# Twenty channel-mixer steps ahead of a chunk's first score, and query stores issued by the scalar engine

**Trace summary.** How to read it: one execution, slowest core, us unless ns; L and a number is a source line. 1 busy time by engine, 2 the same in 40 slices (tenths; PEclk the granted TensorE clock), 3 DMA queues, 4 the chain that set the end, 5 groups by cost and what they waited for, 6 DMA issues and landing times.

```text
span 4407.0 us, 81413 instructions; the slowest of 8 cores (4388.4 to 4407.0 us)
## 1 busy us (share of the span) xinstructions
PE 4039.1 (92%) x27080; PEld 1959.5 (44%) x27080; DVE 2136.1 (48%) x3939; ACT 1634.0 (37%) x2116; POOL 1115.4 (25%) x1102
## 2 busy tenths in 40 slices
PE   3758989999999999989999998999999999998988
PEld 1324444444444444445444444444444444444544
DVE  2343454544545355453646446364454536445354
ACT  1324144363323425246232424526332342534620
POOL 4343132211313222131222213222132322213110
PEclk7779999999999999999999999999999999999999
DMA  9888753735556274552746455273464637455243
GB/s 187 181 184 173 229 172 97 222 108 168 183 165 196 91 231 128 166 171 82 222 135 218 151 175 172 82 229 118 158 190 151 210 99 220 131 165 174 87 159 116
DMA packets 390049, 715.54 MB, mean 162 GB/s; under 512 B 42000, under 2 KB 95376, under 8 KB 389648
## 3 DMA queue, kind: packets, MB, share of 16 engines
q1 hardware_dynamic: 299808, 559.68, 40.2%
q0 software_dynamic: 37856, 56.00, 8.0%
q10 hardware_dynamic: 51984, 94.66, 6.5%
HBM read 662.36 MB, written 97.26 MB: 172 GB/s over the span
## 4 chain that ended last, share of the span: by engine, by line
PE 72%; DVE 8%; SPq 6%; DMA 6%; issue 4%; POOL 2%; ACT 1%; DVEq 0%; ACTq 0%; POOLq 0%
PE bpair L804 25%; PE bpair L815 14%; PE bpair L605 11%; PE bpair L641 8%; PE bpair L656 6%; PE bpair L769 5%; SPq L1299 4%; PE bpair L783 4%; DMA Qa<-qd 3%; SPq L1319 2%; DVE H L948 1%; DVE lnst L936 1%; DMA wbf<-w 1%; DVE H L1112 1%; DMA w<-wall 1%
## 5 line engine op out<-in xcount | busy, mean ns | idle before, releaser
L873 ACT ACTIVATE pt<-bpair 128x1024 bf16<-128x1024 f32 x1012 | 1034.0, 1024 | 1056.1 <-PE bpair L641 1052.5
L804 PE MATMUL bpair<-hT,w 128*128 128x512 bf16 x5632 | 1377.5, 386 | 1.2 <-ACT hT L892 1.2
L605 PE MATMUL bpair<-xT,w 128*128 128x512 bf16 x3712 | 838.4, 381 | 39.9 <-DMA w<-wall 24.6
L804 PEld LDWEIGHTS bpair<-hT,w 128*128 128x128 bf16 x5632 | 517.5, 99 | 657.1 <-issue 130.6
L1213 POOL TENSOR_SCALAR_AFFINE_SELECT pt<-pt 128x1024 bf16<-128x1024 bf16 x364 | 397.1, 1093 | 1241.7 <-ACT pt L873 1241.5
L815 PE MATMUL bpair<-w,act 128*128 128x512 bf16 x2816 | 653.4, 380 | 3.0 <-DMA w<-wall 3.0
L1123 DVE SCALAR_TENSOR_TENSOR tm<-sg,bpair 128x512 f32<-128x512 f32 x352 | 241.9, 687 | 714.5 <-ACT sg L899 713.1
L605 PEld LDWEIGHTS bpair<-xT,w 128*128 128x128 bf16 x3712 | 360.9, 98 | 493.7 <-issue 71.6
L656 PEld LDWEIGHTS bpair<-V,pt 128*128 128x128 bf16 x7584 | 358.5, 99 | 275.1 <-issue 69.0
L880 ACT ACTIVATE sg<-bpair 128x512 f32<-128x512 f32 x256 | 152.8, 597 | 745.6 <-PE bpair L605 745.6
L656 PE MATMUL bpair<-V,pt 128*128 128x65 bf16 x7584 | 390.7, 195 | 41.0 <-POOL pt L1213 28.4
(11 more groups left out here) (110 smaller groups left out, 3254.5 us busy)
## 6 DMA issues: line engine op xcount, KB each, us to landing
w<-wbf SPq DMA_DIRECT2D x1582, 256.0 KB, 4.5
w<-wbf ACTq DMA_DIRECT2D x238, 256.0 KB, 5.0
H<-x SPq DMA_DIRECT2D x64, 512.0 KB, 5.8
out<-H SPq DMA_DIRECT2D x64, 512.0 KB, 4.1
w<-wall POOLq DMA_DIRECT2D x123, 256.0 KB, 11.0
wbf<-w ACTq DMA_DIRECT2D x123, 256.0 KB, 7.2
qd<-ro SPq DMA_DIRECT2D x160, 128.0 KB
xT<-xt POOLq DMA_DIRECT2D x16, 1024.0 KB, 12.6
```

Source lines behind the costliest of these rows:

```text
L605: mm = t.matmul(k.bank[b], w[:, j * 128:(j + 1) * 128], k.xT[:, j, :], start=j == 0, stop=j == 7)
L804: mm = t.matmul(k.bank[b], w[:, j * 128:(j + 1) * 128], k.hT[:, j, :], start=j == 0, stop=j == 7)
L873: a.activation(out=k.pt[u % 4][:], in_=k.pair[e % 2][:], func=AF.Exp, scale=0.125).then_inc(*s["exp"].tick(u))
```

**Old kernel.**

| | before |
|---|---|
| median of 3 runs | 4405.15 us (4403.16 to 4406.62) |
| profiled execution's own time | 4408.04 us |
| its span, slowest core | 4407.0 us (cores: 4388.4 to 4407.0) |
| TensorE matmul busy | 4039.1 us, 92% of the span |
| VectorE busy | 2136.1 us, 48% |
| ScalarE busy | 1634.0 us, 37% |
| GpSimd busy | 1115.4 us, 25% |
| DMA | 715.54 MB, mean 162 GB/s |
| chain that ended last | PE 72%, DVE 8%, SyncE's issuing 6%, DMA 6%, issue 4% |

**Reference program.**

```python
def token_mixer(u, w_in, sinks, ...):
    z = u @ w_in
    qa, ka, va, qn, kc, vc, ksl, vsl, kw, vw, g_nsa, g_merge = jnp.split(z, cuts, axis=-1)
    qa = rope(heads_q(qa, A_KV_HEADS, A_REP), pos)
    ka = rope(heads_kv(ka, A_KV_HEADS), pos)
    oa = banded_attention(qa, ka, heads_kv(va, A_KV_HEADS), A_WINDOW, sinks.reshape(A_KV_HEADS, A_REP))
    qn = heads_q(qn, B_KV_HEADS, B_REP)
    qn_rot = rope(qn, pos)
    kcmp = compress(heads_kv(kc, B_KV_HEADS), ...)
    vcmp = compress(heads_kv(vc, B_KV_HEADS), ...)
    o_cmp, p_cmp = compressed_attention(qn, kcmp, vcmp)
    idx = select_blocks(p_cmp)
    o_slc = selected_attention(qn_rot, ..., idx)
    o_win = banded_attention(qn_rot, ..., B_WINDOW, None)
    ...
    y = gm[:, :, 0] * (oa @ w_proj_a) + gm[:, :, 1] * (ob @ w_proj_b)
    return y @ w_out

def reference(x, ...):
    for l in range(DEPTH):
        m = token_mixer(x, ...)
        h = layer_norm(ALPHA * x + m, ln1_g[l], ln1_b[l])
        f = (jax.nn.silu(h @ w_gate[l]) * (h @ w_up[l])) @ w_down[l]
        x = layer_norm(ALPHA * h + f, ln2_g[l], ln2_b[l])
    return x
```

**Patch.** Twenty instead of eight channel-mixer steps are put ahead of a chunk's first unit; their gate-and-up pairs 0 to 3 use bank pairs 6, 4, 2, 0. The first compressed unit stands before the third window tile of mixer A. Ends of mixer A's tiles count double when the rest of the steps is spread. ScalarE issues the stores of `zq`, each half after its own eviction; SyncE's `w6` and `w7` go.

```diff
-    out = band("a", q0, 1) + band("a", q0 + 1, 1) + band("a", q0 + 2, 1) + [("c", q0, 0, True, True)] + band("a", q0 + 3, 1)
+    out = band("a", q0, 1) + band("a", q0 + 1, 1) + [("c", q0, 0, True, True)] + band("a", q0 + 2, 1) + band("a", q0 + 3, 1)
...
-        b = 2 * (hc % 4) if alone else (4 if hc == 1 else 6)
+        b = 2 * (hc % 4) if alone else 6 - 2 * hc if hc < 4 else 6
...
-        st += [("s" + k, c, int(i)) for k, i in ("w0", "w1", "w6", "w2", "w7", "w3", "r0", "r1", "w4", "r6", "r2", "r7", "r3", "w5", "r4", "r5")]
+        st += [("s" + k, c, int(i)) for k, i in ("w0", "w1", "w2", "w3", "r0", "r1", "w4", "r6", "r2", "r7", "r3", "w5", "r4", "r5")]
...
-            heavy[x + 3] = 2 if kind == "c" and qt >= 8 else 1
+            heavy[x + 3] = 2 if kind == "a" or kind == "c" and qt >= 8 else 1
...
-        fi = min(len(fill), 8)
+        first = 20
+        fi = min(len(fill), first)
...
-            while fill and fi < 8 + share * m // total:
+            while fill and fi < first + share * m // total:
...
                 a.copy(out=k.zq[g][:, h, :], in_=k.bank[st[4 + h]]).then_inc(*s["qev"].tick((c, g, h)))
+                act.wait_ge(s["qev"], (c, g, h))
+                d = k.qd[6 + g].rearrange("p c -> (p c)").rearrange("(h p r t) -> h r p t", h=2, p=32, r=4)
+                a.dma_start(out=d[h], in_=k.zq[g][:, h, :]).then_inc(s["wr%d" % (6 + g)].sem, 16)
+            s["wr%d" % (6 + g)].mark(c, 32)
...
-            if i >= 6:
-                sp.wait_ge(s["qev"], (c, i - 6, 1))
-                src = k.zq[i - 6]
-            else:
-                sp.wait_ge(s["ro"], 6 * c + i)
-                src = k.ro[(6 * c + i) % 3]
+            sp.wait_ge(s["ro"], 6 * c + i)
+            src = k.ro[(6 * c + i) % 3]
```

**After the run.** The kernel needs nearly the same time, 0.25% more.

The change was forecast to bring 112 us and brought none. Against runs of the kernel before taken beside it, the new kernel takes 1.0025 times as long, with a 95% interval of 1.0013 to 1.0037: about 11 us more. The four undisturbed executions took 4412.2, 4415.7, 4415.8 and 4419.0 us. Some executions of every kernel here had the cores of one or both dies at a lower granted clock; they are left out, and on one of the chips used for the experiments the second die was a little low throughout, so experiments are compared with the kernel before on the same chip, and all rows are of core 3.

The account below looks back on a forecast made before the run. TensorE was taken to bound the kernel. 9.5 + 2.5 - 3 - 1 - 0.5 = 7.5 us per chunk, 112 us over 15 chunks, gave 4293 us, with 4245 to 4375 us holding it 8 times in 10.

Parts of the forecast that it names:

- The moved steps cover the wait for the queries, 9.5 us per chunk: At a chunk's first score: twelve moved steps, 48 matmuls, 10.6 us, fill TensorE's wait; 9.5 us off each of 15 chunks.
- The twenty steps use up the prefetched weights, and the wait for the next ones costs 3 us per chunk: Behind the first score: all ten prefetched weight blocks are used up, so the next step waits about 3 us.
- 4 us sooner: In SyncE's order: without two stores of unrotated queries, it reaches the next weight loads about 4 us sooner.
- the 4 to 5 us assumed: For the next weight loads: a block lands some 4 to 5 us after its issue.
- The clock is regained, 2.5 us per chunk: In and behind the old wait, clock 0.75 and 0.88: TensorE kept busy regains most of the loss, 2.5 us per chunk.
- ScalarE's four issues cost 1 us per chunk: In the twenty steps: ScalarE's four issues delay its evictions, and so the steps, by about 1 us.
- Thinner filling costs 0.5 us: In the attention: thinner filling, with the moved steps gone from there, costs 0.5 us per chunk.
- The way to the slower side that was named: ScalarE's issues hold up projections 6 us, weight wait 8 us, clock low: about 4440 us; slower by over 0.2%: 0.08.

**Why the prediction was wrong.**

The main cause: twenty steps ahead of the first score use all ten weight blocks that are in the ring by then, and the next loads stand in SyncE's order behind every store and read-back of the queries. TensorE waited 95.0 us for those weights, a mean of 6.8 us in each of 14 chunks, where it had waited 9.3 us for the window queries. With four of the loads issued ahead of the last store and read-backs, and nothing else changed, that wait was 1.4 us and the ratio to the kernel before 0.9802 instead of 1.0025. The same early loads in the kernel before, without the twelve moved steps, brought nothing: 4415.7 and 4421.5 us beside 4410.0 to 4414.9.

Point by point:

- **The moved steps cover the wait for the queries, 9.5 us per chunk.** Right. Before, that wait was 9.3 us in a usual chunk; it was left in 2 of 16 chunks, 27.5 us of 177.3.
- **The twenty steps use up the prefetched weights, and the wait for the next ones costs 3 us per chunk.** This is the term that failed first. The wait was foreseen with its mechanism, but it measured 6.8 us. The forecast let SyncE reach the loads 4 us sooner, since two stores had left its order. Counted from the first matmul of the compression, which stands ahead of the twenty steps, it got there after 21.2 us instead of 22.1 (1388.50 - 1367.34, 1396.69 - 1374.61), 0.9 us sooner, and 1.4 us sooner in the mean of chunks 2 to 14 (21.4 instead of 22.8). The block then landed 4.8 us after its load began, within the 4 to 5 us assumed. The stores that left did show at first: in the mean the first read-back went out 3.3 us sooner. But the order behind it waits for data to land more than for a turn, and the last store went out only 1.3 us sooner. In the chunk read it was issued at 1377.60, and the last read-back behind it was through at 1388.41. The Trainium skill, Perfetto Trace Analysis, section "DMA Instruction — HWDGE (DVE, Sync)", says of the last descriptor, which signals only after the write is confirmed, that this can take surprisingly long when the target is HBM. The trace agrees as far as the delay goes: 9.5 us from the end of that store's issue (1378.89) to the end of the read-back that waited for it. Which part of it is the confirmation, it does not show.
- **The clock is regained, 2.5 us per chunk.** Wrong, and by the same step: it took for granted that TensorE would not stop. It still stopped for over 6 us, the granted clock was 0.73 over the 8.5 us from the first score on, and in the 8 us behind the second score of chunks 2 to 14 the lower clock took 1.4 us per chunk instead of 0.6. With four loads issued earlier the clock was 1.00 through the same stretches. The term was also too large. It was read from one chunk, which lost 1.7 us in the 8 us behind its second score (0.79), where the mean chunk lost 0.6; with the 1.2 us lost in the 2.4 us before that score (0.50), I estimate 1.8 us per chunk that could be regained. The two terms hang together: a wait shortened from 9.3 to 6.8 us gives back 2.5 us, a wait taken away gives the clock besides. The Trainium skill, TensorE: Matmul & The Clock Gate, section "HAM oscillation — how this bites in real kernels", describes this pattern, a stop for a DMA that makes each next burst start slow. The trace agrees: four matmuls took 1.87 us behind the stop and 1.04 us where there was none.
- **ScalarE's four issues cost 1 us per chunk.** Mis-sized: 2.1 us between the merge and the next compression. ScalarE issued each store in 0.53 us, and the two weight loads behind the last one took 2.53 us instead of 0.81 in the chunk read (2.2 instead of 0.9 in the mean), so that its next eviction began late and the transposes waited for its casts of H (`hbf`), 38.2 us in all instead of 14.2. With the stores back on SyncE this stretch was 82.8 us again, but the weight wait grew from 95.0 to 109.9 us. The stores alone, in the kernel before, gave 1.0024: the small loss with which the whole change ended is of that size.
- **Thinner filling costs 0.5 us.** Mis-sized: the stretch from the second score to the merge shrank by 8.1 us where 10.5 us of work had left it, 2.4 us short. 0.9 us of that are more waits (59.3 instead of 46.9 us over 14 chunks), 0.8 us the longer dip of the clock just counted; the rest was not followed, and the new order of units was never run alone.

The sum had 9.5 + 2.5 - 3 - 1 - 0.5 = 7.5 us per chunk. Measured were 9.3 - 6.8 = 2.5 us less wait at the chunk's start, nothing from the clock, 2.1 us lost to the stores and 2.4 us in the attention: 2.0 us slower by these rounded parts, 1.2 us slower by the chunks' means, where parts overlap and small ones are missing. The range's upper end of 4375 us supposed that at least a quarter of the expected gain would stay. The way to the slower side that was named had the right two parts, each too large: ScalarE's stores at 6 us, measured 2.1, and the wait for weights at 8 us, measured 6.8. That the loss came out so near to nothing is a balance of these terms and was not foreseen.

**What to carry to other kernels.**

When work is pulled in front of a wait, ask what that work itself uses up, and when the engine that refills it gets its turn: here ten weight blocks, refilled only behind a chain of stores and read-backs. Count the time from one mark to the instant at which the *next* need is served, before and after, rather than the length of the old wait: here the second score came 7.3 us later after the compression's start, for 10.5 us of work put in front of it. A small loss can be partly absorbed by another wait. Putting the stores back on SyncE shortened a chunk by 0.8 us while the wait for weights stood (264.9 to 264.1) and by 1.2 us once it was gone (257.0 to 255.8). So take the largest wait first and then measure the rest again.

**What the runs showed of the hardware.**

Moving two of SyncE's eight stores per chunk to ScalarE did not make the rest land sooner: between the kernels before and after, the median load on SyncE took 4.5 and 4.8 us to land, that of `Qa` 7.6 and 8.2. The Trainium skill, DMA: Bandwidth & Descriptors, section "Issuing engines are not separate DMA queues", says that transfers started by several engines run on the same 16 DMA engines and interleave, and that only issue time is saved. The trace agrees. What had not been expected is the price on the other side: the issue of two weight loads on ScalarE went from 0.81 to 2.53 us right behind the stores, and from 0.9 to 2.2 us in the mean of chunks 2 to 14.
